# Decoder step on one core: the sample sequences' attention steps set between the prompt's last steps instead of behind them

## The chip, the cores and the metric

The kernel runs on one core of a Trainium2 chip. The core has a matrix engine (TensorE, PE in the profile, its weight loads PEld), three engines for elementwise work (VectorE or DVE, ScalarE or ACT, GpSimd or POOL) and a queue engine that issues transfers (SyncE, SP). They run at the same time and meet at semaphores. The metric is the device time of one execution in microseconds (us).

## The reference

One inference step of a 2-layer decoder trunk over 512 prompt tokens and 8 sample sequences of 4 new tokens each. A layer has two token mixers, an mLSTM and a sparse attention, then gates, an output projection and a SwiGLU mixer:

```
h = rmsnorm(x, norm1_g)
u, v, o, ig, fg, q, kv, ng, ga, gb = split_cols(h @ w_in)
h_a = mlstm_branch(u, v, o, ig, fg, ...)
h_b = nsa_fn(q, q_rot, pos, k_cmp, v_cmp, k_sel, v_sel, k_win, v_win, gates)
merged = sigmoid(ga) * (h_a @ w_branch_a) + sigmoid(gb) * (h_b @ w_branch_b)
x = x + merged @ w_out
g_ff, u_ff = split(rmsnorm(x, norm2_g) @ w_ffn_up, 2)
x = x + (silu(g_ff) * u_ff) @ w_ffn_down
```

The attention has three branches, whose outputs are weighted by gates and added:

```
p_c = masked_softmax(q . kc * scale)        o_c = p_c . vc      (compressed keys, branch 0)
p_s = masked_softmax(q_rot . ks * scale)    o_s = p_s . vs      (selected keys, branch 1)
p_w = masked_softmax(q_rot . kw * scale)    o_w = p_w . vw      (window keys, branch 2)
out = g0 * o_c + g1 * o_s + g2 * o_w
```

It has 8 query heads over 2 key heads of width 64. With these sizes every block is selected. A prompt token sees up to 512 keys, a sample token 256 cached ones and the new ones of its own sequence.

## The kernel before

A layer is one block of five instruction streams, one for each engine, written out in the order in which that engine runs them; two layers are two passes of a loop. The attention stands between the projections and the late products (line 809) that make the gates, the branch projections, the output projection and the feed-forward part.

**Steps.** The attention is a list of steps, `STEPS`. A prompt step is one block i of 128 queries (`TT` = 4 blocks), one key head g, one or two branches and two query heads; the step with branch 0 takes all four query heads of g and ends the pair (i, g). For i of 2 and 3 a pair has five steps: branches 1, 2, 1, 2, then 0. The samples have two groups of four sequences, and a group has three steps: branches 1, 2, 0. There are 38 steps, k = 0 to 37. Here "T" is the transposing of a step's probabilities (line 1018, for samples 1067), "S" its scores (lines 997 and 999, for samples 1053 to 1057), "O" its output (lines 1033 and 1036, for samples 1077 to 1084).

**TensorE's order.** In turn k it runs T of step k, S of step k + 3 and O of step k, and so on to the last step. S has its banks of PSUM by branch (`score`), and waits until ScalarE has taken the exponentials of the step that had them before. A sample output of branch 1 or 2 is two matmuls with the new values (1079) and eight with cached ones (1084), each with 128x128 weights and only 32 moving columns; the trace records each float32 matmul as two.

**ScalarE's order** in turn k: the output of the pair that has just ended, out of PSUM (`outputs`, 1353 or 1360); `att_scale(k + 1)` (1345); the transposed probabilities of step k that are its part, out of PSUM (1394, or 1396 and 1397 for samples); and `att_exp` (1335) of the step whose turn has come. **VectorE's order**: mask and maximum of the scores of k + 3 (1695, 1698), the reciprocals and gates of a step (1710 to 1721), and the first piece of a prompt step's transposed probabilities out of PSUM (1749).

**After the attention**, TensorE waits for all exponentials and for the output of every pair (`ENDS`) and begins the late products. Their weights are split into a rounded part (`split_high`, a cast on ScalarE, 1196) and the rest (`split_low`, on VectorE, 1466). The first two of these splits lie in memory that holds prompt queries until the last prompt scores are done; they stand in the turns of the first two sample steps (`LAST_PROMPT` + 1 and + 2). Cached selected pages and windows of the samples are loaded by POOL (726, 731).

Of the kernel before, what the change touches and what calls it, by code (L numbers as in the profile page):

```python
# [43 lines left out]
NH, NKV, HD = 8, 2, 64  # L44
# [4 lines left out]
TT = SEQ // P  # L49
# [53 lines left out]
QSPLIT, LSPLIT = 4, 12  # L103
# [55 lines left out]
def build_step(nc, xT_in, W_in, small_in, const_in, c0_in, pages_in, table_in, win_in, cwin_in,  # L159
               y_out, fm_out, raw_out, knew_out, tm_out, u_out, pC_out, pn_out, m_out, sC_out, oldwin_out):  # L160
    with ExitStack() as ctx:
# [3 lines left out]
        def sem(name):  # L165
            s = ctx.enter_context(nc.semaphore(name))
            layer_sems.append(s)
            return s
# [31 lines left out]
        def split_weights(n):  # L200

            if n >= LSPLIT:
                return late_w[:, n % SRING, 0, :], late_w[:, n % SRING, 1, :], SRING
            hi, lo = gate_w if n < QSPLIT else query_w
            return hi[:, n % 2, :], lo[:, n % 2, :], 2
# [193 lines left out]
        s_done = sem("s_done")  # L399
# [54 lines left out]


        STEPS = []
        for i, g in [(i, g) for i in range(TT) for g in range(NKV)] + [(None, 0), (None, 1)]:
            if i is None:
                STEPS += [(None, g, None, 1, (br,), br) for br in (1, 2, 0)]
                continue  # L460
            for rp in range(2):
                if i < 2:
                    STEPS.append((i, g, 2 * rp, 2, (1, 2), 1 + rp))
                else:
                    STEPS += [(i, g, 2 * rp, 2, (br,), br) for br in (1, 2)]
            STEPS.append((i, g, 0, R, (0,), 0))
        NSTEP = len(STEPS)
# [11 lines left out]
        def chunks_of(k):  # L479
            return [(x, blocks) for x, (kk, blocks) in enumerate(CHUNKS) if kk == k]  # L480
# [8 lines left out]
            return same[-1] if same else None  # L489


        LAST_PROMPT = max(k for k in range(NSTEP) if STEPS[k][0] is not None)


        ENDS = [k for k in range(NSTEP) if STEPS[k][4] == (0,)]
# [34 lines left out]
        def exp_turn(n):  # L530

            return n - 3 if before(n) is None else max(n - 3, before(n))
# [9 lines left out]
        def evac_shape(k, blocks):  # L542

            i, _, _, heads, _, _ = STEPS[k]
            return (P if i is None or blocks[0][0] else NCP), len(blocks) * heads * P

        def evac_on_act(x):

            k = CHUNKS[x][0]
            return STEPS[k][0] is None or chunks_of(k)[0][0] != x  # L550
# [19 lines left out]
        def split_used(eng, n):  # L570

            kind, m = SPLITS[n]
            if kind != "dn":
                eng.wait_ge(pair_done, GROUP[("b", m) if kind == "ab" else SPLITS[n]] + 1)
            else:
                f, u = divmod(m, NFH)
                if u < NFH - 1:
                    eng.wait_ge(dn_used, f * (NFH - 1) + u + 1)
                else:
                    eng.wait_ge(pair_done, GROUP[("dn", f * KC + KC - 1)] + 1)  # L580
# [21 lines left out]
        with nc.Fori(0, DEPTH) as layer:  # L602
            with nc.Block() as block:
# [561 lines left out]
                def _(act):  # L1165
# [21 lines left out]
                    def split_high(n):  # L1187

                        if n >= len(SPLITS):
                            return  # L1190
                        hi, _, slots = split_weights(n)
                        if n not in (0, 1, QSPLIT, QSPLIT + 1, LSPLIT, LSPLIT + 1, LSPLIT + 2):
                            split_used(act, n - slots)
                        u = UNIT[SPLITS[n]]
                        act.wait_ge(unit_landed[u % RING], 16 * (u // RING + 1))
                        act.copy(hi, ring[:, u % RING, :]).then_inc(wh_ready, 1)  # L1196
# [142 lines left out]
                    def att_scale(k):  # L1339

                        if not own_total(k):
                            return
                        act.wait_ge(weight_ready, scaled_through(k))
                        for r in range(parts_of(k)):
                            ins = act.activation(prob(k)[:, r, :], prob(k)[:, r, :], ACT.Copy, scale=stat[:, 8 + k % 3, r:r + 1])  # L1345
                        ins.then_inc(p_ready, 1)

                    def outputs(k):

                        i, g, _, _, _, _ = STEPS[k]  # L1350
                        act.wait_ge(o_done, pieces_through(k))
                        if i is not None:
                            act.copy(hbT[g * HD:(g + 1) * HD, :, i * P:(i + 1) * P],
                                     ps[g * HD:(g + 1) * HD, 7, :].rearrange("p (r t) -> p r t", r=R)).then_inc(hb_ready, 1)
                        else:
                            for kv in range(NKV):
                                o = ps[kv * HD:(kv + 1) * HD, 7, 0:P].rearrange("p (b g r t) -> p b g r t", b=4, g=NKV, r=R)
                                d = hbT[kv * HD:(kv + 1) * HD, :, SEQ + 16 * g:SEQ + 16 * g + 16].rearrange("p r (b t) -> p b r t", b=4)
                                for b4 in range(4):
                                    ins = act.copy(d[:, b4], o[:, b4, kv])  # L1360
                            ins.then_inc(hb_ready, 1)
# [20 lines left out]
                    for k in range(NSTEP):  # L1382
                        if k and k - 1 in ENDS:
                            outputs(k - 1)
                        if k + 1 < NSTEP:
                            att_scale(k + 1)
                        for x, blocks in chunks_of(k):
                            if evac_on_act(x):
                                rows, cols = evac_shape(k, blocks)
                                act.wait_ge(t_done, x + 1)  # L1390
                                if x >= 2:
                                    act.wait_ge(o_done, x - 1)
                                if STEPS[k][0] is not None or blocks[0][0] == 0:
                                    act.copy(PT[0:rows, x % 2, 0:cols], ps[0:rows, 5 + x % 2, 0:cols]).then_inc(t_free[x % 2], 1)
                                else:
                                    act.copy(PT[:, x % 2, 0:2 * P], ps[:, 5 + x % 2, 0:2 * P])
                                    act.copy(PT[0:NS, x % 2, 2 * P:3 * P], ps[0:NS, 5 + x % 2, 2 * P:3 * P]).then_inc(t_free[x % 2], 1)
                        for n in range(3, NSTEP):
                            if exp_turn(n) == k:
                                att_exp(n)  # L1400
                        if k in (LAST_PROMPT + 1, LAST_PROMPT + 2):

                            act.wait_ge(s_done, LAST_PROMPT + 1)
                            act.wait_ge(qb_ready, 1)
                            split_high(LSPLIT + k - LAST_PROMPT - 1)
                    outputs(NSTEP - 1)


# [29 lines left out]
                def _(dve):  # L1438
# [20 lines left out]
                    def split_low(n):  # L1459

                        if n >= len(SPLITS):
                            return
                        u = UNIT[SPLITS[n]]
                        dve.wait_ge(wh_ready, n + 1)
                        hi, lo, _ = split_weights(n)
                        dve.tensor_tensor(lo, ring[:, u % RING, :], hi.bitcast(F32),  # L1466
                                          ALU.subtract).then_inc(wl_ready, 1)
# [271 lines left out]
                    for k in range(NSTEP):  # L1739

                        if 1 < k + 1 < NSTEP and exp_turn(k + 1) == k - 1:
                            weight_and_max(k + 1, None)
                        for x, blocks in chunks_of(k):
                            if not evac_on_act(x):
                                rows, cols = evac_shape(k, blocks)
                                dve.wait_ge(t_done, x + 1)
                                if x >= 2:
                                    dve.wait_ge(o_done, x - 1)
                                dve.tensor_copy(PT[0:rows, x % 2, 0:cols], ps[0:rows, 5 + x % 2, 0:cols]).then_inc(t_free[x % 2], 1)
                        early = k + 2 if k + 2 < NSTEP and exp_turn(k + 2) < k else None  # L1750
                        later = k + 3 if k + 3 < NSTEP else None
                        if early is not None or later is not None:
                            weight_and_max(early, later)
                        if k in (LAST_PROMPT + 1, LAST_PROMPT + 2):
                            split_low(LSPLIT + k - LAST_PROMPT - 1)

                    dve.wait_ge(hb_ready, len(ENDS))
                    dve.wait_ge(nsa_stored, 48)
# [292 lines left out]
```

## Time and profile before

| | us |
|---|---|
| median of 3 runs | 2224.91 (2222.01 to 2229.21) |
| the profiled execution | 2228.5, its span 2227.0 |
| TensorE busy in the span | 2108.8 (95%) |
| VectorE, ScalarE, GpSimd busy | 982.3, 684.8, 103.3 |
| mean granted TensorE clock | 0.934 of full speed |

The granted clock is given as a share: 1.00 is 2.4 GHz and 0.50 is 1.2 GHz. A matmul's busy time includes the end of its pipeline, which the next one overlaps, so the time that it costs in a row of matmuls is read from start to start. Of a row with several matmuls the duration given is from the first start to the last end.

### The profile page before, as it was taken

What the parts mean: (1) busy time and instruction counts of PE and PEld (TensorE: products, weight loads), DVE (VectorE), ACT (ScalarE), POOL (GpSimd) and SP (SyncE); (2) the same over time, 40 slices, a digit from 0 to 9 for tenths busy, and PEclk for the clock granted to TensorE, in tenths of its full rate; (3) what the DMA queues carried; (4) which work ended last, traced back from release to release, by engine and by line L of the source; (5) the groups of instructions that cost most, each with busy time, mean ns of one, the idle gap of its engine ahead of it and who ended that gap; (6) DMA issues with size and microseconds to landing.
All of it is one profiled execution on the core that took longest, in us unless ns stands there. A gap on an engine that the chain in (4) does not pass through costs nothing. (4 is left out here: it accounts for less than half of the span.)

```text
span 2227.0 us, 34293 instructions
## 1 busy us (share of the span) xinstructions
PE 2108.8 (95%) x14028; PEld 1828.2 (82%) x14028; DVE 982.3 (44%) x1664; ACT 684.8 (31%) x1287; POOL 103.3 (5%) x144
## 2 busy tenths in 40 slices
PE   6989998999999999999779899999999999999996
PEld 5575794569999999999755758845699999999995
DVE  3144654643345443444222356546433454424443
ACT  2442235643223221222114323346522232212221
POOL 0012112000000000000000121110000000000000
PEclk9997797979999999999889978969799999999998
DMA  6211143002222222221042012420022222222211
GB/s 251 77 48 38 62 132 126 1 20 77 86 94 87 86 86 89 93 86 57 31 156 105 20 48 84 131 96 1 21 85 94 87 86 86 88 93 86 86 48 41
DMA packets 48114, 176.31 MB, mean 79 GB/s; under 512 B 6506, under 2 KB 6538, under 8 KB 47506
## 3 DMA queue, kind: packets, MB, share of 16 engines
q1 hardware_dynamic: 40754, 144.80, 19.2%
q0 software_dynamic: 7200, 29.27, 3.9%
q8 instruction: 114, 1.87, 0.3%
q14 instruction: 46, 0.38, 0.0%
HBM read 163.46 MB, written 14.71 MB: 80 GB/s over the span
## 5 line engine op out<-in xcount | busy, mean ns | idle before, releaser
L809 PE MATMUL ps<-xh,late_w 128*128 128x272 f32 x3840 | 644.8, 289 | 1.8 <-issue 1.8
L809 PEld LDWEIGHTS ps<-xh,late_w 128*128 128x128 f32 x3840 | 544.2, 189 | 2.5 <-issue 2.3
L1466 DVE TENSOR_TENSOR late_w<-ring,late_w 128x1024 fp32r<-128x1024 f32 x196 | 240.2, 1226 | 653.3 <-ACT late_w L1196 653.3
L1196 ACT CAST late_w<-ring 128x1024 fp32r<-128x1024 f32 x196 | 205.3, 1047 | 726.0 <-PE ps L809 726.0
L809 PE MATMUL ps<-xl,late_w 128*128 128x272 f32 x1920 | 396.9, 288 | 0.0
L809 PEld LDWEIGHTS ps<-xl,late_w 128*128 128x128 f32 x1920 | 302.8, 189 | 0.0
L809 PE MATMUL ps<-ah,late_w 128*128 128x272 f32 x1408 | 234.7, 288 | 0.0
L809 PEld LDWEIGHTS ps<-ah,late_w 128*128 128x128 f32 x1408 | 198.7, 188 | 0.0
L1335 ACT ACTIVATE slab<-ps,stat 128x31 f32<-128x31 f32 (+5 forms) x204 | 84.5, 450 | 117.0 <-DVE stat L1698 117.0
L809 PE MATMUL ps<-mh,late_w 128*128 128x272 f32 x576 | 98.9, 288 | 0.0
L999 PE MATMUL ps<-slab 64*128 64x512 f32 (+2 forms) x192 | 92.8, 610 | 0.0
L1036 PE MATMUL ps<-slab,vkv 128*64 128x256 f32 x320 | 90.7, 428 | 0.0
L1036 PEld LDWEIGHTS ps<-slab,vkv 128*64 128x64 f32 x320 | 43.9, 150 | 50.2 <-issue 33.1
L771 PE MATMUL ps<-slab,ring 128*128 128x272 f32 x256 | 63.0, 410 | 21.0 <-DVE slab L1478 19.8
L809 PEld LDWEIGHTS ps<-mh,late_w 128*128 128x128 f32 x576 | 82.4, 189 | 0.1
L829 PE MATMUL ps<-ring,slab 128*128 128x512 f32 (+1 forms) x160 | 81.7, 592 | 0.0
L809 PE MATMUL ps<-al_first,late_w 128*128 128x272 f32 x384 | 79.3, 288 | 0.0
L771 PEld LDWEIGHTS ps<-slab,ring 128*128 128x128 f32 x256 | 50.8, 200 | 33.9 <-issue 21.3
L1018 PEld LDWEIGHTS ps<-const,slab 128*128 128x128 f32 (+1 forms) x384 | 43.0, 143 | 36.5 <-issue 24.1
L1345 ACT ACTIVATE slab<-slab,stat 128x128 f32<-128x128 f32 (+4 forms) x140 | 69.0, 555 | 10.7 <-DVE stat L1721 10.4
L1018 PE MATMUL ps<-const,slab 128*128 128x128 f32 (+1 forms) x384 | 60.0, 296 | 8.5 <-ACT slab L1345 8.5
L809 PE MATMUL ps<-al_rest,late_w 128*128 128x272 f32 x320 | 66.2, 288 | 0.0
(299 smaller groups left out, 2975.8 us busy)
## 6 DMA issues: line engine op xcount, KB each, us to landing
ring<-in_W SPq DMA_DIRECT2D x262, 512.0 KB, 3.2
slab<-in_pages POOLq DMA_DIRECT2D x64, 128.0 KB, 2.5
slab<-in_c POOLq DMA_DIRECT2D x8, 512.0 KB, 9.4
out_sC<-slab POOLq DMA_DIRECT2D x8, 512.0 KB, 3.0
slab<-in_win POOLq DMA_DIRECT2D x2, 2048.0 KB, 8.5
out_oldwin<-in_cwin POOLq DMA_DIRECT2D x2, 2016.0 KB, 14.4
xT<-in_xT SPq DMA_DIRECT2D x8, 272.0 KB, 4.4
out_y<-slab SPq DMA_DIRECT2D x8, 272.0 KB, 2.1
```

What stands on the lines that cost most here:

```text
L771: mm = pe.matmul(out[:, a, :], w[:, k, :], src[:, k, a * NHALF:(a + 1) * NHALF], start=(k == 0), stop=(k == kcs - 1))
L809: mm = pe.matmul(out[:, a, :], w[:, k * P:(k + 1) * P], x[:, a * NHALF:(a + 1) * NHALF], start=start, stop=stop)
L829: pe.matmul(ps[0:rows, s, :], x, w[:, 0:512], start=(k == 0), stop=(k == KC - 1))
L999: mm = pe.matmul(out[:, r], qrT[hd, r0 + r, i * P:(i + 1) * P], kT[hd, brs[0] - 1:brs[-1], 0:(i + 1) * P], start=True, stop=True)
L1018: mm = pe.transpose(ps[0:rows, 5 + x % 2, at:at + P], part, ident)
L1036: mm = pe.matmul(out, vkv[:, j, (br - 1) * P + g * HD:(br - 1) * P + (g + 1) * HD], PT[:, x % 2, 2 * c * P:2 * (c + 1) * P], start=(br == ...
L1196: act.copy(hi, ring[:, u % RING, :]).then_inc(wh_ready, 1)
L1335: ins = act.activation(prob(k)[:, r, :], score(k)[:, r, :], ACT.Exp, bias=stat[:, k % 3, r:r + 1], accum_out=stat[:, 3 + k % 3, r:r + 1] i ...
L1345: ins = act.activation(prob(k)[:, r, :], prob(k)[:, r, :], ACT.Copy, scale=stat[:, 8 + k % 3, r:r + 1])
L1466: dve.tensor_tensor(lo, ring[:, u % RING, :], hi.bitcast(F32), ALU.subtract).then_inc(wl_ready, 1)
```

## The change

The two groups of sample steps no longer stand behind the last prompt step. The first is set ahead of the last but one pair of the prompt (block 3, head 0), the second between the last two pairs. So the samples are steps 22 to 24 and 30 to 32, block 3 is steps 25 to 29 and 33 to 37, and the list ends with a prompt step. The two weight splits move to the turns of the last two steps, and wait until the scores of all steps are done.

```
         STEPS = []
-        for i, g in [(i, g) for i in range(TT) for g in range(NKV)] + [(None, 0), (None, 1)]:
+        order = [(i, g) for i in range(TT) for g in range(NKV)]
+        for i, g in order[:-2] + [(None, 0), order[-2], (None, 1), order[-1]]:
...
-        LAST_PROMPT = max(k for k in range(NSTEP) if STEPS[k][0] is not None)
+        assert STEPS[-1][0] is not None
...
-                        if k in (LAST_PROMPT + 1, LAST_PROMPT + 2):
+                        if k >= NSTEP - 2:
 
-                            act.wait_ge(s_done, LAST_PROMPT + 1)
+                            act.wait_ge(s_done, NSTEP)
                             act.wait_ge(qb_ready, 1)
-                            split_high(LSPLIT + k - LAST_PROMPT - 1)
+                            split_high(LSPLIT + k - NSTEP + 2)
...
-                        if k in (LAST_PROMPT + 1, LAST_PROMPT + 2):
-                            split_low(LSPLIT + k - LAST_PROMPT - 1)
+                        if k >= NSTEP - 2:
+                            split_low(LSPLIT + k - NSTEP + 2)
```

Everything else follows from the list. Lines below the first edit have a number one higher in the changed kernel (1084 is 1085 there).

TensorE before, at the first sample group (names: slab holds queries, keys and probabilities, ps is PSUM, vkv the new values): the output of the last prompt step, then the first sample step with sample scores inside it.

```order
L1033 MATMUL ps<-slab 64x256 x2
L1067 MATMUL ps<-const,slab 128x128 x2
L1067 MATMUL ps<-const,slab 32x128
L1056 MATMUL ps<-slab 32x256
L1057 MATMUL ps<-slab 32x32
...
L1079 MATMUL ps<-slab,vkv 128x128
L1084 MATMUL ps<-slab 128x32 x8
```

TensorE in the changed kernel, at the same group, which now stands behind block 2:

```order
L1034 MATMUL ps<-slab 64x256 x2
L1068 MATMUL ps<-const,slab 128x128 x2
L1068 MATMUL ps<-const,slab 32x128
L1000 MATMUL ps<-slab 128x512 x2
L1080 MATMUL ps<-slab,vkv 128x128
L1085 MATMUL ps<-slab 128x32 x8
L1068 MATMUL ps<-const,slab 128x128 x2
L1068 MATMUL ps<-const,slab 32x128
L1000 MATMUL ps<-slab 128x512 x2
L1080 MATMUL ps<-slab,vkv 128x128
L1085 MATMUL ps<-slab 128x32 x8
```

Inside the sample steps stand prompt scores (1000) now, and inside three earlier prompt steps the sample scores.

VectorE before, around the first of the two weight splits (1466), which stands between small operations on sample scores:

```order
L1698 TENSOR_REDUCE stat<-ps 128x1
L1466 TENSOR_TENSOR late_w<-ring,late_w 128x1024 [waits wh_ready]
L1710 TENSOR_SCALAR stat<-stat 128x1 [waits exp_done]
L1695 TENSOR_TENSOR ps<-ps,const 128x32 [waits s_done]
L1715 RECIPROCAL stat<-stat 128x1 [waits dve_step]
```

VectorE in the changed kernel, in the last two steps:

```order
L1728 TENSOR_TENSOR slab<-slab,stat 128x4x31 [waits dve_step]
L1750 COPY slab<-ps 128x512 [waits o_done,t_done]
L1467 TENSOR_TENSOR late_w<-ring,late_w 128x1024 [waits wh_ready]
L1750 COPY slab<-ps 31x512 [waits o_done,t_done]
L1467 TENSOR_TENSOR late_w<-ring,late_w 128x1024 [waits wh_ready]
L1467 TENSOR_TENSOR late_w<-ring,late_w 128x1024 [waits wh_ready,nsa_stored,hb_ready]
```

The first split has moved ahead of the copy (1750) of the last step's probabilities, for which the last output waits.

## Rows read from the trace of the kernel before

**Rows 1.** Windows by stage: length, busy PE, PEld, DVE, ACT, POOL, then clock, DMA.

```profile
423.88:475.63 51.75, 51.34 (x266) 28.51 (x265) 32.80 (x90) 32.03 (x80) 0.00 (x0) 1.00 0.00 1
475.63:504.89 29.26, 24.25 (x132) 19.94 (x131) 5.82 (x20) 10.68 (x43) 0.00 (x0) 0.53 0.11 37
1581.59:1610.85 29.26, 24.25 (x131) 19.94 (x131) 5.82 (x20) 10.67 (x43) 0.00 (x0) 0.53 0.11 37
```

**Rows 2.** Timeline of PE, sample steps: start, duration, engine, line, op, idle before.

```profile
473.78 0.43 PE L1053 MATMUL ps<-slab 128*32 128x128 f32 x8
474.62 1.07 PE L1033 MATMUL ps<-slab 31*64 31x256 f32 x4 [0.41 <-DVE slab L1749]
475.63 0.55 PE L1067 MATMUL ps<-const,slab 128*128 128x128 f32 x3
476.10 0.66 PE L1056 MATMUL ps<-slab 128*32 128x256 f32 x8
...
477.88 0.76 PE L1079 MATMUL ps<-slab,vkv 32*128 32x128 f32 x2 [1.05 <-ACT slab L1397]
478.57 3.62 PE L1084 MATMUL ps<-slab 128*128 128x32 f32 x16
482.00 0.88 PE L1067 MATMUL ps<-const,slab 128*128 128x128 f32 x3
...
492.60 0.76 PE L1079 MATMUL ps<-slab,vkv 32*128 32x128 f32 x2 [2.09 <-ACT slab L1397]
...
504.89 0.79 PE L809 MATMUL ps<-xh,late_w 128*128 128x272 f32 x2 [0.91 <-issue]
```

**Rows 3.** Windows of 3 us inside the sample steps, columns as in Rows 1.

```profile
478.00:481.00 3.00, 3.00 (x14) 2.77 (x14) 1.29 (x2) 1.82 (x4) 0.00 (x0) 0.50 0.02 5
484.00:487.00 3.00, 3.00 (x15) 2.78 (x14) 1.12 (x5) 1.79 (x4) 0.00 (x0) 0.50 0.00 0
```

**Rows 4.** Timeline of PE, prompt steps of block 3 at full clock.

```profile
435.66 1.09 PE L1018 MATMUL ps<-const,slab 128*128 128x128 f32 x8
436.68 1.98 PE L999 MATMUL ps<-slab 64*128 64x512 f32 x4
438.60 1.94 PE L1036 MATMUL ps<-slab,vkv 128*64 128x256 f32 x8
440.47 1.09 PE L1018 MATMUL ps<-const,slab 128*128 128x128 f32 x8
...
467.16 0.66 PE L1056 MATMUL ps<-slab 128*32 128x256 f32 x8
```

**Rows 5.** Timeline of PE, a prompt step of block 1 after a wait.

```profile
365.91 1.97 PE L1018 MATMUL ps<-const,slab 128*128 128x128 f32 x8 [1.89 <-ACT slab L1345]
367.81 3.78 PE L999 MATMUL ps<-slab 64*128 64x512 f32 x4
371.52 3.67 PE L1036 MATMUL ps<-slab,vkv 128*64 128x256 f32 x8
375.13 1.09 PE L1018 MATMUL ps<-const,slab 128*128 128x128 f32 x8
```

**Rows 6.** Timeline of DVE, a prompt step of block 3, and a weight split.

```profile
452.21 0.43 DVE L1695 TENSOR_TENSOR ps<-ps,const 128x256 f32<-128x256 f32 x1 [0.75 <-PE ps L999]
...
453.02 1.22 DVE L1698 TENSOR_REDUCE stat<-ps 128x2 f32<-128x1024 f32 x1
...
479.57 1.23 DVE L1466 TENSOR_TENSOR late_w<-ring,late_w 128x1024 fp32r<-128x1024 f32 x1 [1.59 <-ACT late_w L1196]
```

**Rows 7.** Timeline of ACT, a prompt step of block 3, and sample copies.

```profile
454.28 0.69 ACT L1335 ACTIVATE slab<-ps,stat 128x512 f32<-128x512 f32 x1 [2.55 <-DVE stat L1698]
...
455.62 1.32 ACT L1345 ACTIVATE slab<-slab,stat 128x512 f32<-128x512 f32 x2
...
477.21 0.37 ACT L1396 COPY slab<-ps 128x256 f32<-128x256 f32 x1
```

**Rows 8.** Timeline of POOL, the last load of a selected page in layer one.

```profile
364.55 0.54 POOL L731 DMA_DIRECT2D slab<-in_pages  x1 [0.72 <-issue]
```

## The prediction, made before the changed kernel ran

> **What bounds the kernel now.** I read the page first: TensorE is busy 95% of the span, so only its waits and its clock can give time. The windows by stage then show where the change works. Block 3 and what precedes it run with TensorE busy 51.34 of 51.75 us at clock 1.00; the sample steps behind it last 29.26 us with TensorE busy 24.25 us at a mean clock of 0.53, the same in both layers [rows 1]. So the sample tail loses in two ways: 5.01 us of waits, and half speed. The timeline shows the waits (1.05 and 2.09 us for ScalarE's copies, 0.91 us before the first late product) [rows 2]. The one thing the reader must see is in the 3 us windows: at 478 and at 484 us TensorE is busy 3.00 of 3.00 us, and the clock stays at 0.50 [rows 3]. It is not the waits that keep it there. Those stretches are matmuls of 32 moving columns, 16 records in 3.43 us (478.57 to 482.00) [rows 2]. A prompt step after a wait also runs at half speed, but gets full speed back: its T, S and O take 9.22 us from start to start, and the next T is fast again (1.09 against 1.97 us for x8) [rows 5].
>
> **What is saved if the clock holds.** The instructions are the same, so I price the tail's matmuls at full clock. A branch step's T is 0.47 us (475.63 to 476.10); its O is 4.12 us at half clock (477.88 to 482.00) [rows 2], so 2.06 at full. Had the 32-column matmuls no better pace than full-clock transpositions (1.02 us for 8, or 0.128 each [rows 4], x16 = 2.05 instead of 1.72), O would be 2.39; I take the half, as their cost at half clock is the weight load's. Four such steps: 4 x 2.53 = 10.1. Two branch-0 steps, one transposition (a third of 0.47) and two 128-column matmuls (half of the 0.69 us from 477.88 to 478.57): 2 x 0.5 = 1.0. Scores inside the tail: two of 0.65 (0.66 with its narrow part behind it, from 467.16 to the next output) and one of 0.43 [rows 2, 4]: 1.7. Sum 12.9, against 29.26: 16.4 us saved for each layer.
>
> From that go the waits that the new order has. (a) In step 24 (and 32), the branch-0 sample step, O needs ScalarE's copy of T, which stands behind exp of step 26 and the scaling of step 25. From the end of S of step 26: mask and maximum take 2.03 us and 0.1 to begin (452.21 to 454.24 [rows 6]), the two exponentials 1.34 (454.28 to 455.62), the scaling 1.32 [rows 7], the copy 0.3, with the hand-overs 5.2. TensorE has O 2.06, T 0.16, S 1.92 in that time and a short wait (next): it stands 0.85 us. (b) In the same way O of step 23 waits 0.17. Two groups: 2.04 us. (c) The wait of 0.41 us before the output of a pair's last step, where the next S is only 0.43 long [rows 2], comes twice instead of once: +0.41. (d) At the end no scores stand between T and O any more, so the copies out of PSUM are bare: 0.3 and 0.4 us in steps 35 and 36, 0.8 in step 37, where VectorE's copy also stands behind a weight split of 1.23 us [rows 6], and 0.9 before the first late product as now [rows 2]: 2.4. Bounds for (d): 1.5 (the splits hidden) to 5.0 (both bare). Together 4.85, and the gain with a full clock is 11.5 us a layer, 23.1 in both. The output of step 22, which now waits 1.05 us, waits for nothing: S of 1.92 us stands between, and output copy, scaling and copy on ScalarE end about 2.1 us after the previous output.
>
> Hidden anyway: the selected pages. The last is issued at 364.55 us [rows 8] and lands 2 to 3 us later; the first sample scores move from 467 to about 424 us. The two split weights are needed 6 us apart, their ring slots come free later, but eight units lie ahead.
>
> **What the clock takes back.** In the new sample steps TensorE runs T 0.47, S 1.92, O 2.06: nearly half of the time are 32-column matmuls, and S uses 64 of the 128 rows of the array. Rows 3 say that the first kind alone does not earn the full clock; no row has the mix. The nearest rows are block 3 (holds, 1.00) and the sample tail (0.50), and by content the mix lies between, nearer to the tail: the tail's windows hold the same O and T. I expect the clock to fall in each group, and not to return before dense outputs of block 3 have run, as in [rows 5]. Price of one fall early in the group, after step 22: step 23 at half speed is T 0.88, S 3.71 (367.81 to 371.52), O 4.12 = 8.71 against 0.47 + 1.92 + 0.17 + 2.06 = 4.62: +4.1. Step 24 is 0.29 + 3.71 + 0.69 = 4.69 against 0.16 + 1.92 + 0.85 + 0.35 = 3.28: +1.4 (its wait is hidden then). The first prompt step behind is 9.22 [rows 5] against 4.81 (435.66 to 440.47) [rows 4]: +4.4. Sum 9.9. A fall in step 24: 0.9 (half of S) + 4.4 = 5.3. I give the early fall 6 in 10: 8.1 us on average. Four groups in two layers: 32.2.
>
> Bounds of this term: 0 (no fall) and, where the clock falls before step 22's scores and stays low, a further 4.2 a group, 56 in all.
>
> The late products begin at half speed now; after steps with waits again I expect the same, so no term.
>
> **Sum.** -23.1 + 32.2 = +9.1. The profiled execution has 2228.5 us (span 2227.0), so the changed kernel would show about 2238; against the median of 2224.91 that is 2234.
>
> **A rule of the skill, and where the trace differs.** The trace keeps 0.50 through windows without any gap [rows 3]. The Trainium skill, page "TensorE: Matmul & The Clock Gate", section "HAM oscillation — how this bites in real kernels", ties the loss of the clock to idle gaps between bursts of matmuls, longer than any in the new order. By that rule, the trace does not agree: it would give the first rival's time.
>
> **Rivals.**
> 1. The clock holds through the mixed steps (the other side: faster). Place: steps 22 to 24 and 30 to 32. For it: block 3 holds 1.00 with a wait of 0.41 in it, and the largest new wait is 0.85; the 64-row scores at full pace fill 43% of the group. Against: rows 3. It decides when no fall is seen in any group: 2224.9 - 23.1 = 2202. If the clock falls in one group of the four or only late, the time is between; with about 2.9 average falls the gain is used up. 15%.
> 2. It falls in only about half of the groups, or late in all (4 x 5.3 = 21.2): -23.1 + 16 to 21 = -7 to -2, 2218 to 2223: no change that can be told. 14%.
> 3. The clock falls in the groups' first step and stays low into the second prompt step (4 x 13.9 = 55.6, less 23.1 = +32): 2257. For it: in the sample tail the clock never returns. Against: dense outputs stand within 9 us. 7%.
> 4. The end of the list is the bound: with no sample steps behind, the splits on ScalarE and VectorE and the bare copies cost 5.0 instead of 2.4 a layer, +5 us in all, on top of either case; 2239 with the forecast. It moves the time, not the sign.
> 5. The change does not do what it says: the samples' latency is still exposed, in steps 24 and 32 (0.85 us each). This is priced in (a); if each group had all of the present 4.1 us of waits before its last product, the gain would be about 17 in place of 23.1.
>
> **Chances.** Forecast (a fall in three or four groups, 2225 to 2247) 64%, rival 1 15%, rival 2 14%, rival 3 7%. A difference of 0.3% (6.7 us) is about what a measurement of this kernel can tell from none. Faster by more: rival 1 and a little of 2, 0.18. Slower by more: rival 3 and three quarters of the forecast, 0.55. Same: 0.27. The range 2210 to 2250 leaves out rival 1 and most of rival 3; the forecast's own is 2225 to 2247.
>
> **What would show it.** Right: clock near 0.5 in steps 23 to 25 and 31 to 33 of both layers; 1085 x16 taking 3.6 us there and not 1.8; the scores 1000 x4 beside them 3.78, not 1.98; the stretch from the turn of step 19 to the first late product, now 81.01 us (423.88 to 504.89 [rows 1]), 83 to 89 us. Wrong: these rows at full clock, the stretch at about 70 us, and 2202 us in all. The wait of 0.85 before 1078 shows or is absent with the same clock. If the stretch is short but the kernel is not faster, a loss has moved into the late products.

## The result, and the profile after

| | before | after |
|---|---|---|
| time, median (range, runs) | 2224.15 us (2222.01 to 2229.21, 4) | 2242.97 us (2239.77 to 2243.67, 4) |
| span of the profiled execution | 2227.0 us | 2238.2 us |
| mean granted clock | 0.934 | 0.930 |

The changed kernel is slower: ratio 1.0078, 95% interval 1.0059 to 1.0098, or 18.8 us by the medians. The forecast was 2234 us and slower, with a range of 2210 to 2250. So the kernel moved the way that was forecast, and by about twice as much (18.8 us for 9.1).

The page of the profile after shows 16.5 us more busy TensorE than before (2125.3 against 2108.8), from the same work:

```profile
PE 2125.3 (95%) x14028; PEld 1830.1 (82%) x14028; DVE 981.7 (44%) x1664; ACT 684.4 (31%) x1287; POOL 103.6 (5%) x144
```

The windows of the kernel after, with the columns of [rows 1], go from the turn of step 19 (its transposing, T) to the first late product in layer one (six windows) and layer two (five, one left out). The second window is step 22; the third goes on through steps 23 and 24 and the first prompt step behind the group (to 457.40) into the turn of the next one, where the speed comes back.

```profile
422.01:430.19 8.18, 7.76 (x73) 4.66 (x72) 6.00 (x24) 3.94 (x14) 0.00 (x0) 1.00 0.00 1
430.19:434.88 4.69, 4.69 (x26) 3.11 (x26) 2.05 (x5) 2.12 (x7) 0.00 (x0) 0.98 0.02 5
434.88:458.70 23.82, 23.82 (x60) 13.07 (x61) 6.93 (x17) 10.23 (x31) 0.00 (x0) 0.50 0.00 0
458.70:471.36 12.66, 12.25 (x101) 7.76 (x99) 7.17 (x27) 6.74 (x19) 0.00 (x0) 1.00 0.00 1
471.36:495.85 24.49, 24.49 (x79) 14.25 (x78) 8.50 (x19) 10.69 (x35) 0.00 (x0) 0.65 0.00 1
495.85:509.56 13.71, 11.53 (x65) 7.32 (x65) 7.79 (x20) 8.79 (x19) 0.00 (x0) 1.00 0.11 31
1531.31:1539.49 8.18, 7.77 (x73) 4.66 (x72) 6.00 (x24) 3.94 (x14) 0.00 (x0) 1.00 0.00 1
1539.49:1571.17 31.68, 31.68 (x103) 18.29 (x102) 10.60 (x27) 15.12 (x47) 0.00 (x0) 0.62 0.01 1
...
1580.66:1612.32 31.66, 31.66 (x102) 18.27 (x101) 10.59 (x27) 14.79 (x47) 0.00 (x0) 0.62 0.00 1
1612.32:1622.13 9.81, 7.63 (x42) 4.57 (x41) 5.69 (x11) 4.85 (x8) 0.00 (x0) 1.00 0.14 46
```

Read two columns. The difference of length and busy PE is the waits: 3.01 us over layer one's stretch (87.55 less 84.54), against 5.42 before (81.01 less 51.34 and 24.25 [rows 1]). The change did remove waits. The clock column says what it cost: 0.50 for 23.82 us behind step 22, in which TensorE has no wait at all. The stretch is 87.55 us (422.01 to 509.56) and 90.82 us (1531.31 to 1622.13), against 81.01 before in either layer. These are +6.5 and +9.8, together +16.4 us.

The spans differ by 11.2 us only. The other 5 us lie ahead of the edited steps: the turn of step 19 of layer one comes 1.87 us sooner, and 3.2 us are won back between the first late product of layer one and step 19 of layer two. Before had the low clock longer ahead of that second place, as the mean clock of these windows shows (before, then after):

```profile
1440.00:1529.85 89.85, 85.01 (x319) 46.20 (x318) 48.86 (x131) 50.07 (x163) 12.23 (x22) 0.79 0.23 71
```

```profile
1440.00:1531.31 91.31, 84.69 (x372) 47.46 (x368) 48.65 (x131) 51.91 (x169) 12.96 (x22) 0.85 0.26 82
```

TensorE's work there is the same in both, so I take this for a difference of executions and don't credit it to the change. Another run bears this out: wide_before (below) has the code of before up to the first sample output, and in the attention of layer one, from 340 to 370 us, its mean clock is 0.61 against 0.74 in before.

The timeline of TensorE after, first group of layer one, with the columns of [rows 2]. L1068 is the turn, L1000 the scores, L1080 and L1085 the branch outputs, L1078 the branch-0 output; L1019 and L1037 are turn and output of prompt steps.

```profile
430.19 0.55 PE L1068 MATMUL ps<-const,slab 128*128 128x128 f32 x3
430.67 1.98 PE L1000 MATMUL ps<-slab 64*128 64x512 f32 x4
432.58 0.48 PE L1080 MATMUL ps<-slab,vkv 32*128 32x128 f32 x2
433.00 2.08 PE L1085 MATMUL ps<-slab 128*128 128x32 f32 x16
434.88 0.88 PE L1068 MATMUL ps<-const,slab 128*128 128x128 f32 x3
435.70 3.78 PE L1000 MATMUL ps<-slab 64*128 64x512 f32 x4
...
440.12 3.62 PE L1085 MATMUL ps<-slab 128*128 128x32 f32 x16
443.56 0.45 PE L1068 MATMUL ps<-const,slab 128*128 128x128 f32 x1
...
448.24 1.92 PE L1019 MATMUL ps<-const,slab 128*128 128x128 f32 x8
450.08 3.78 PE L1000 MATMUL ps<-slab 64*128 64x512 f32 x4
453.79 3.67 PE L1037 MATMUL ps<-slab,vkv 128*64 128x256 f32 x8
457.40 1.67 PE L1019 MATMUL ps<-const,slab 128*128 128x128 f32 x8
```

From 434.88 every operation has the duration that it has at half clock (scores 3.78 for 1.98, turn of a prompt step 1.92 for 1.09 [rows 4]), and no row has an idle time ahead of it. The last row, at 457.40, is where it ends: 1.67 us lies between the two prices of a turn. The first 16 matmuls of 32 columns ran at full clock; the speed went at their end. All four groups of the execution go this way, with the fall inside or at the end of the first branch output, from 434.7, 475.7, 1544.1 and 1585.0 us. The clock stays at 0.50 for 23.9, 17.1, 23.9 and 23.9 us.

### The profile page after: what moved, and what is told of

Read it like the earlier page. It is cut to its first block and busy times, and to the rows that moved or that the text cites. A ratio compares the mean times of both kernels' runs of the same rounds, so it can differ in the third digit from the quotient of the medians.

```text
span 2238.2 us, 34293 instructions
## 1 busy us (share of the span) xinstructions
PE 2125.3 (95%) x14028; PEld 1830.1 (82%) x14028; DVE 981.7 (44%) x1664; ACT 684.4 (31%) x1287; POOL 103.6 (5%) x144
## 3 DMA queue, kind: packets, MB, share of 16 engines
q1 hardware_dynamic: 40754, 144.80, 18.8%
q8 instruction: 114, 1.87, 0.3%
## 5 line engine op out<-in xcount | busy, mean ns | idle before, releaser
L1000 PE MATMUL ps<-slab 64*128 64x512 f32 (+2 forms) x192 | 111.9, 717 | 0.0
L1037 PE MATMUL ps<-slab,vkv 128*64 128x256 f32 x320 | 95.1, 444 | 1.4 <-DVE slab L1750 1.4
L1037 PEld LDWEIGHTS ps<-slab,vkv 128*64 128x64 f32 x320 | 45.5, 156 | 50.4 <-issue 31.7
L1019 PEld LDWEIGHTS ps<-const,slab 128*128 128x128 f32 (+1 forms) x384 | 47.9, 154 | 36.4 <-issue 21.8
L1696 DVE TENSOR_TENSOR ps<-ps,const 128x256 f32<-128x256 f32 (+4 forms) x76 | 32.4, 427 | 100.0 <-PE ps L1000 78.6
L1019 PE MATMUL ps<-const,slab 128*128 128x128 f32 (+1 forms) x384 | 64.4, 312 | 9.5 <-ACT slab L1346 9.5
```

The source lines that it names most:

```text
L1000: mm = pe.matmul(out[:, r], qrT[hd, r0 + r, i * P:(i + 1) * P], kT[hd, brs[0] - 1:brs[-1], 0:(i + 1) * P], start=True, stop=True)
L1019: mm = pe.transpose(ps[0:rows, 5 + x % 2, at:at + P], part, ident)
L1037: mm = pe.matmul(out, vkv[:, j, (br - 1) * P + g * HD:(br - 1) * P + (g + 1) * HD], PT[:, x % 2, 2 * c * P:2 * (c + 1) * P], start=(br == ...
L1696: return dve.tensor_tensor(t, t, bc(mask.unsqueeze(1), [P, parts_of(k), width_of(k) - lo]), ALU.add)
```

## The experiments

The theory: the mixture in the sample steps (32-column matmuls beside scores on 64 of 128 rows) does not hold the full clock, and each group then drags dense prompt steps down with it. The rivals are that the waits ScalarE causes are the loss, or that the end of the list is. Each ratio below is to runs of the kernel before that were made beside the experiment (their medians are 2223.45 to 2228.45 us).

**wide_after**: the changed kernel, in which each branch-output matmul streams all 128 columns of the turned probabilities in place of its sequence's own 32. (The sample outputs are thereby not each sequence's own.)

```
-   mm = pe.matmul(ps[:, 7, 32 * b4:32 * b4 + 32], v, PT[:, x % 2, j * P + 32 * b4:j * P + 32 * b4 + 32],
+   mm = pe.matmul(ps[:, 7, 0:P], v, PT[:, x % 2, j * P:(j + 1) * P],
                   start=False, stop=False)
```

> The changed kernel, with each of the sample outputs' cached-value matmuls moving all 128 columns of the transposed probabilities instead of 32; the weight loads, the order and every wait stay. The sample outputs are no longer each sequence's own. Theory (the 32-column matmuls between the prompt scores lose TensorE's clock): the granted clock stays at 1.00 in the sample steps and in the prompt steps behind them, the output of a sample step is 2.1 us at full clock, the stretch from the turn of step 19 to the first late product is about 70 us in place of 87.6 and 90.8, and the whole is 2201 us (2195 to 2207) against 2224 of before. Rival (the waits of the new order, 0.35 to 0.8 us each, lose the clock or the time): they are all still there, so 2240 to 2246.

Measured: 2204.06 us (2201.29 to 2205.59), ratio 0.9901 [0.9885 to 0.9918]. The same order is 0.8% slower than before with narrow outputs and 1.0% faster with wide ones, though TensorE streams four times the columns in these outputs. Its TensorE timeline, first group of layer one:

```profile
429.76 0.55 PE L1068 MATMUL ps<-const,slab 128*128 128x128 f32 x3
430.24 1.98 PE L1000 MATMUL ps<-slab 64*128 64x512 f32 x4
...
432.56 2.05 PE L1085 MATMUL ps<-slab 128*128 128x128 f32 x16
434.45 0.49 PE L1068 MATMUL ps<-const,slab 128*128 128x128 f32 x3
434.87 1.98 PE L1000 MATMUL ps<-slab 64*128 64x512 f32 x4
436.79 0.48 PE L1080 MATMUL ps<-slab,vkv 32*128 32x128 f32 x2
437.20 2.05 PE L1085 MATMUL ps<-slab 128*128 128x128 f32 x16
...
439.29 1.98 PE L1000 MATMUL ps<-slab 64*128 64x512 f32 x4
441.83 0.49 PE L1078 MATMUL ps<-slab 128*128 128x128 f32 x2 [0.56 <-ACT slab L1395]
...
450.80 1.09 PE L1019 MATMUL ps<-const,slab 128*128 128x128 f32 x8
...
459.28 1.07 PE L1034 MATMUL ps<-slab 31*64 31x256 f32 x4 [0.41 <-DVE slab L1750]
460.29 0.55 PE L1068 MATMUL ps<-const,slab 128*128 128x128 f32 x3
460.76 2.84 PE L1000 MATMUL ps<-slab 64*128 64x512 f32 x4
```

At full clock 16 matmuls cost 2.05 us with 128 columns and 2.08 with 32. The weight loads of the 16 fill that time in both (1.86 and 1.94 us), so the wide ones are free, and the clock holds through this group. The wait that the prediction called (a) now shows, with 0.56 us. These rows also give each step's full-clock price, against which the falls are counted below. Three of the four groups keep the clock. In the second group of layer one it still falls, for 6.8 us from 461.8, inside the scores of step 30 (the last row above): that is ahead of this group's first output, so the outputs' width can't be what lost it there. Layer two has no fall, and its stretch is 69.57 us long:

```profile
1514.20 0.87 PE L1019 MATMUL ps<-const,slab 128*128 128x128 f32 x6
...
1583.77 0.49 PE L810 MATMUL ps<-xh,late_w 128*128 128x272 f32 x2 [0.72 <-issue]
```

**wide_before**: the same edit in the kernel before.

> The kernel before, with the same widening from 32 to 128 columns. The sample outputs are no longer each sequence's own. Theory (narrow matmuls keep the clock at half speed in the tail): the clock still falls after the waits of 0.41 and 1.05 us at the first sample step, but comes back within the tail; the tail is 20 to 23 us instead of 29.3, so 2208 us (2203 to 2214). Rival (the waits hold the clock down): the tail keeps 0.50 and 29 us, 2224.

Measured: 2217.84 us (2214.08 to 2224.53), ratio 0.9955 [0.9942 to 0.9968]: between the two expectations, and in neither's range. In the tail of layer one the clock comes back and falls again (low from 479.9 for 6.8 us and from 493.6 for 10.2 us). That is 17.0 us of low clock, where the kernel before has 30.7 us without a break (from 477.4). Bare waits stand between the outputs here, one of them now 3.15 us, and wide outputs alone don't hold the clock through them. So the narrow matmuls are about half of the low tail. Of its length they are little in this profile, 27.75 us (478.23 to 505.98) for 29.26, since waits take the place of slow matmuls.

**one_group**: before with the order changed for the first group only; the second stays at the end.

```
-  for i, g in [(i, g) for i in range(TT) for g in range(NKV)] + [(None, 0), (None, 1)]:
+  pairs = [(i, g) for i in range(TT) for g in range(NKV)]
+  for i, g in pairs[:-2] + [(None, 0)] + pairs[-2:] + [(None, 1)]:
```

> The kernel before with only the first sample group set ahead of block 3, the second left at the end of the list, with the weight splits in its first two steps as before. Theory (each group between prompt steps costs 7 to 10 us a layer of half clock and brings back about 6): one fall in each layer in the moved group, 2229 us (2224 to 2235). Rival (the loss of the changed kernel is at the end of the list, where bare copies and the splits now stand ahead of the late products): that end is as before here, so the moved group only gains, 2212 us.

Measured: 2235.37 us (2232.87 to 2239.11), ratio 1.0042 [1.003 to 1.0055]; the stretch is 84.96 and 85.04 us, +4.0 in each layer. The rival needed a gain, since sample steps end the list as in before. There is a loss, so the end of the list is not what costs. The moved group falls early in both layers and stays low for 23.9 us (from 435.8 and 1541.6). 2235.37 lies just above the expected range of 2224 to 2235.

**together**: the changed kernel, with both groups between the last two pairs, so that one stretch of prompt work follows them.

```
-  for i, g in order[:-2] + [(None, 0), order[-2], (None, 1), order[-1]]:
+  for i, g in order[:-1] + [(None, 0), (None, 1), order[-1]]:
```

> The changed kernel with both sample groups between the last two prompt pairs, one behind the other. Theory (what counts is how much prompt work stands in or right behind half-clock stretches): only three prompt scores and one first prompt step instead of six and two run at half clock, one long fall a layer instead of two, 2234 us (2228 to 2239), faster than the changed kernel's 2243. Rival (the clock is not the price, the number of sample steps away from the end is): 2243, as the changed kernel.

Measured: 2237.69 us (2237.0 to 2243.46), ratio 1.0058 [1.0037 to 1.0078]. The two falls of a layer become one, of 41.0 us from 459.7 and 34.1 us from 1569.0. The 2234 expected was too low by 4 us, inside its range. The interval overlaps that of the changed kernel, so the time alone is inconclusive; the sum of the low stretches fell only from 41.0 and 47.8 us a layer to 41.0 and 34.1.

**swap_after**: a way to keep the whole computation without narrow moving operands. The operands are exchanged: the 32 probability columns are loaded as weights and the 128 columns of cached values stream. The four sequences' outputs land on four groups of 32 rows of PSUM, and the loop now goes through the four sequences inside each page instead of the other way round. Once a group, the result is turned back (`turned_in`). The outputs of the new values and of branch 0 are exchanged in the same way.

```
-   for b4 in range(4):
-       b = 4 * hb + b4
-       for j in range(NPG):
+   for j in range(NPG):
+       for b4 in range(4):
+           b = 4 * hb + b4
...
-   mm = pe.matmul(ps[:, 7, 32 * b4:32 * b4 + 32], v, PT[:, x % 2, j * P + 32 * b4:j * P + 32 * b4 + 32],
+   mm = pe.matmul(ps[32 * b4:32 * b4 + 32, 7, 0:P], PT[:, x % 2, j * P + 32 * b4:j * P + 32 * b4 + 32], v,
                   start=False, stop=False)
...
+  pe.transpose(ps[:, 7, P:2 * P], turned_in[:, :], ident).then_inc(turned_back, 1)
...
+  act.copy(turned_in[:, :], ps[:, 7, 0:P]).then_inc(rows_copied, 1)
```

> The changed kernel, with the operands of the sample outputs exchanged: the transposed probabilities (32 columns) are the weights and the cached values (128 columns) move, for four sequences at a time in four column groups; the output comes out turned, so each group adds one copy, one transposition and keeps its eight small copies. The computation is complete. Theory (columns that move hold the clock): no narrow stretch is left, a sample output is 0.8 to 1.1 us in place of 2.1 (full) or 4.1 (half clock), the clock is at 1.00 in most of the sample steps; but the shorter output leaves waits of 1.4 and 2.0 us for ScalarE's copies in a group, which may lose it once. 2200 us (2190 to 2212), against 2243 of the changed kernel. Rival (not the columns, but mixed steps as such lose the clock): half clock in the groups, 2225 or more.

Measured: 2216.41 us (2212.22 to 2221.11), ratio 0.9969 [0.9958 to 0.998]. Faster than before, but 16 us above the expectation: a miss. The TensorE timeline tells why:

```profile
433.99 1.98 PE L1003 MATMUL ps<-slab 64*128 64x512 f32 x4
436.91 0.48 PE L1087 MATMUL ps<-vkv,slab 32*128 32x128 f32 x2 [0.94 <-ACT slab L1418]
437.32 0.65 PE L1092 MATMUL ps<-slab 128*32 128x128 f32 x16
...
438.16 3.77 PE L1003 MATMUL ps<-slab 64*128 64x512 f32 x4
```

The 16 matmuls of the exchanged output take 0.65 us and not 2.08. Whether the narrow weights or the new order of the loop gives more of this was not tried apart. It shortens TensorE's part of the step, so ScalarE's copy is late by 0.94 us, and 1.2 us behind that wait the clock is at half (from 438.1). Each of the four groups has this wait, and three lose the clock within 1.3 us of it; the last one (wait at 1571.9) keeps 1.00 though a second wait of 1.07 us follows.

**swap_before**: the same exchange in the kernel before.

> The kernel before with the same exchange of operands. Complete computation. Theory: the tail has half of its matmul time left, waits for ScalarE and VectorE take its place and the clock still falls, 18 to 22 us in place of 29.3: 2208 us (2200 to 2216). So the move of the sample groups is worth 0 to 15 us once the outputs are wide, where it cost 19 with narrow ones. Rival (the waits are the tail's length): 2220 or more.

Measured: 2213.19 us (2209.53 to 2214.94), ratio 0.9949 [0.9929 to 0.9969]; inside the range expected. A low stretch of 23.9 us a layer is left (from 479.5 and 1575.2 us), where the tail's waits are.

**swap2_after**: swap_after with ScalarE's order mended. In a sample step the copy of the turned probabilities (`evacuate`) comes ahead of the next scaling, and the exponential of a prompt step behind a group comes one turn later.

```
-   return n - 3 if before(n) is None else max(n - 3, before(n))
+   late = n >= 3 and STEPS[n - 3][0] is None and STEPS[n][0] is not None and n - 3 not in ENDS
+   return n - 3 if before(n) is None else max(n - 3 + late, before(n))
...
+   first = STEPS[k][0] is None
+   if first:
+       evacuate(k)
+   if k + 1 < NSTEP:
+       att_scale(k + 1)
...
+   if not first:
+       evacuate(k)
```

> The changed kernel with exchanged operands of the sample outputs (as swap_after), and ScalarE's order changed in the sample steps: the copy of the transposed probabilities stands ahead of the scaling of the next step, and the exponentials of the first two prompt steps behind a group one turn later, behind that copy. Complete computation. Theory (in swap_after the clock fell once a group right behind the wait of 0.94 us for that copy): the wait is under 0.3 us and the clock stays at 1.00 in the groups, 11 to 14 us less low clock a layer: 2203 us (2197 to 2210). Rival (64-row scores and short outputs lose the clock without any wait): it falls as in swap_after, 2213 to 2217.

Measured: 2199.26 us (2190.48 to 2204.23), ratio 0.9879 [0.9857 to 0.9902]: the fastest kernel of the study, 26 us under before. Its stretch from the turn of step 19 to the first late product in layer one (layer two's, 1515.22 to 1581.58 us, has the same length and clock), as a window, then the timeline of TensorE:

```profile
422.74:489.10 66.36, 61.72 (x398) 34.37 (x397) 38.88 (x110) 42.55 (x124) 0.00 (x0) 1.00 0.02 8
```

```profile
433.73 0.65 PE L1093 MATMUL ps<-slab 128*32 128x128 f32 x16
...
434.78 1.98 PE L1004 MATMUL ps<-slab 64*128 64x512 f32 x4
436.69 0.48 PE L1088 MATMUL ps<-vkv,slab 32*128 32x128 f32 x2
437.10 0.64 PE L1093 MATMUL ps<-slab 128*32 128x128 f32 x16
```

66.36 us against 81.01, at clock 1.00 throughout: 14.65 us a layer, 29.3 in both. Before the output of step 23 there is no wait any more; two new ones of 0.39 and 0.29 us stand behind the group (from 441.5 us), and the clock holds through them.

**swap2_before**: both edits, sample steps at the end. (No prompt step follows a group there, so no exponential is moved.)

> The kernel before with exchanged operands (as swap_before) and the copy of the transposed probabilities ahead of the scaling in the sample steps. Complete computation. Theory: the wait of 1.05 us in the first sample step becomes 0.5, the later ones shrink by up to 0.5 each; the clock may still fall, as the tail has little matmul work in it: 2 to 3 us a layer less than swap_before, 2208 us (2203 to 2213). Rival (VectorE's chain, not ScalarE's order, sets these waits): 2213, as swap_before.

Measured: 2210.94 us (2208.47 to 2217.52), ratio 0.9941 [0.992 to 0.9963]. So once the outputs are exchanged and ScalarE is in time, the move gains 12 us (2210.94 to 2199.26); with narrow outputs it costs 19.

**narrow2_after**: the changed kernel with ScalarE's order of swap2_after alone, outputs narrow as they were. It tells whether swap2_after is fast by its outputs or by its waits.

> The changed kernel with its narrow sample outputs, and only ScalarE's order changed as in swap2_after (copy ahead of the scaling, two exponentials a turn later), so the waits inside the groups are gone at full clock. Complete computation. Theory (the narrow outputs alone lose the clock, as it fell in step 22 or 23 before any such wait): four falls as before, 2243 us (2237 to 2248). Rival (the waits lose it, and swap2_after is fast because it has none): the clock holds, 2200 to 2205.

Measured: 2243.88 us (2241.88 to 2251.89), ratio 1.0087 [1.0064 to 1.011]. The rival, the waits, is refuted. TensorE's timeline of its first group:

```profile
435.51 1.98 PE L1001 MATMUL ps<-slab 64*128 64x512 f32 x4
437.42 0.48 PE L1081 MATMUL ps<-slab,vkv 32*128 32x128 f32 x2
437.83 2.10 PE L1086 MATMUL ps<-slab 128*128 128x32 f32 x16
...
440.55 3.78 PE L1001 MATMUL ps<-slab 64*128 64x512 f32 x4
```

The same fall at the same place, in all four groups (low for 23.9, 17.1, 23.9 and 17.1 us). One wait is common to all these kernels, 0.41 or 0.42 us for VectorE's copy just ahead of each group. It can't be the cause alone, since wide_after and swap2_after have it too.

Ratios to before, in one table:

| outputs | sample steps last | set between |
|---|---|---|
| narrow | 1 | 1.0078 |
| narrow, ScalarE's order mended | not run | 1.0087 |
| 128 moving columns | 0.9955 | 0.9901 |
| exchanged | 0.9949 | 0.9969 |
| exchanged, ScalarE's order mended | 0.9941 | 0.9879 |

## Why the prediction was right, and where its sizes were off

**The mechanism and the sign were right.** Waits go, the granted clock falls in each sample group, and the half-speed prompt steps behind it cost more than the waits gave. Shown by wide_after and narrow2_after: one changes only how many columns stream and removes 39 us (2242.97 to 2204.06), the other changes only ScalarE's order and removes nothing. The size was half of what was measured (9.1 us for 18.8), by the term that is named below.

**The gain at a full clock: 11.5 us a layer predicted, 11.45 found.** From the turn of step 22 to that of step 27, wide_after takes 21.04 us (429.76 to 450.80) at full clock. The changed kernel takes 31.68, 28.39, 31.68 and 31.66 us in its four groups (430.19 to 461.87 and 471.36 to 499.75 in layer one; the windows shown in layer two), so the falls cost 10.64, 7.35, 10.64 and 10.62. Layer one lost 17.99 and got 6.54 us longer; layer two lost 21.26 and got 9.81 us longer. Both leave 11.45, and wide_after's second layer, which has no fall, shows it directly: 69.57 us against 81.01. That it comes so near is in part luck, since within it two errors cancel. The output of 16 narrow matmuls takes 2.30 us at full clock with its two small ones (432.58 to 434.88), not 2.06: the bound of 2.39 was the better choice. That is 0.24 more in each of four outputs, 1.0 us. The waits are smaller, 3.7 us for 4.85: (a) 0.56, not 0.85; (b) none for 0.17 (no wait ahead of the output that begins at 436.79); (c) 0.41, as said; (d) 0.35, 0.35, 0.77 and 0.72 = 2.19, for 2.4. In the changed kernel (a) and (b) don't show, since a TensorE at half speed is later than the copies, as was said of (a). The rows of (c) and (d), in the changed kernel's timeline of TensorE:

```profile
429.19 1.07 PE L1034 MATMUL ps<-slab 31*64 31x256 f32 x4 [0.41 <-DVE slab L1750]
...
501.19 1.95 PE L1037 MATMUL ps<-slab,vkv 128*64 128x256 f32 x8 [0.35 <-DVE slab L1750]
...
504.51 1.94 PE L1037 MATMUL ps<-slab,vkv 128*64 128x256 f32 x8 [0.35 <-DVE slab L1750]
...
507.77 1.07 PE L1034 MATMUL ps<-slab 31*64 31x256 f32 x4 [0.77 <-DVE slab L1750]
509.56 0.57 PE L810 MATMUL ps<-xh,late_w 128*128 128x272 f32 x2 [0.72 <-issue]
```

**The term that was mis-sized: what the clock takes back, 32.2 us predicted, 39.3 found** (the sum of the four falls). This is the step of the sum that failed in size. The price of one early fall was nearly right, part by part: step 23 took 8.68 us (8.71 said), step 24 4.68 (4.69), the first prompt step 9.16 (9.22); 0.6 us more came from the next turn, still at half clock (1.67 us at 457.40). That makes 10.6 for 9.9. What failed is the weight on it: "I give the early fall 6 in 10". All four falls were early, as were all four of narrow2_after, and none was the late kind of 5.3 us. With 10.6 and 7.35 in place of 8.1 the sum is 39.3 less 22.9 = +16.4, the measured lengthening of the stretches, and the median moved 18.8. The 2.4 us between them are not in the stretches; the places ahead of these differ by more than that between executions, and nothing here assigns them. That the late products would give no term came true: the low clock in them is 3.2 us in layer one before (to 508.1) and 3.4 after.

**What the profile was to show.** The stretch was to be 83 to 89 us: it is 87.55 in layer one and 90.82 in layer two, the second just past it for the same reason. L1085 x16 at 3.62 and scores at 3.78 us are as said for step 23; step 22 kept full speed, as said.

**The rivals.** The first (clock holds, 2202) needed no fall; there are four. Yet it priced what the order is worth without falls: wide_after, with one short fall in the groups, stands at 2204. The second (half of the falls, or late ones) is out by the same count. The third (low into the second prompt step) came in part: the low clock reached the next turn, 0.6 us, not the 4 us priced. The fourth, the end of the list, is refuted by one_group and by (d). The fifth, waits still exposed, is refuted by the groups themselves, busy for 23.82 of 23.82 us, and by narrow2_after. Two figures of the rivals were wrong and change nothing here. The scores fill 43% of a branch step (1.92 of 4.45 us), but about half of a group. And waits of 4.1 us in each of the four groups, in place of 1.02, would leave 10.8 us of the 23.1, not 17.

**Idle gaps.** The Trainium skill, page "TensorE: Matmul & The Clock Gate", section "HAM oscillation — how this bites in real kernels", ties such a loss to idle gaps. The trace does not agree: in the group the clock fell behind 4.69 us in which TensorE was busy for 4.69 (second window above). Swap_after shows a second way beside it, falls behind a wait of 0.94 us, in three groups of four; they are gone in swap2_after with the wait.

**What stays open.** Which share the 64-row scores have in the fall was not tried: a widened key operand would have told. Why the low clock ended after 17.1 us in one group and 23.9 in three is not explained by any edit made here. The second group of wide_after in layer one still fell once, for 6.8 us, ahead of its first output: its 64-row scores, the small sample scores and the wait of 0.41 us stand before that place, and no run takes them apart. Whether one long fall (together) is better than two is not separated from the changed kernel.

## What to carry to other kernels

Before work is interleaved to hide waits, look in windows of a few microseconds whether it held the full clock where it stood; if it was at 0.50 while fully busy, it can take its new neighbours down with it, and a prompt step behind it took 9.16 us for 4.74. Mend the operands first (here: make the narrow one the weights and let the wide one stream), then move, then look who is late now: the shorter output exposed a ScalarE copy, and most of the gain came when that was put ahead (ratio 0.9969, then 0.9879). The three edits were worth 26 us in the end; the move by itself cost 19.

## What the runs showed of the chip that was not expected

- A matmul of 32 moving columns with 128 x 128 weights is no cheaper than one of 128 columns: 2.08 against 2.05 us for 16 records at full clock. Their weight loads take 1.94 and 1.86 us. Exchanged, with 32 columns of weights, 128 streaming and the four sequences in turn on four groups of PSUM rows, 16 records take 0.65 us and their weight loads 0.38.
- TensorE's clock can fall with the engine never idle: after 0.98 in a stretch of 4.69 busy microseconds it was 0.50 for 23.9 us, of which the last 10 were prompt steps.
- The clock came back soon where the fall stood in late products alone (3.4 us low at 490.2 and 1582.5 us in swap2_after), and late where 64-row scores and narrow outputs went on (17.1 to 23.9 us in the changed kernel, with TensorE busy all the time). What in this work sets the time was not tried apart.
- The same wait can lose the clock or not: in swap_after one of 0.94 us was followed by half clock in three groups and by full clock in the fourth.
